# Cross attention as two products with prepared matrices, and a new slot order in a recurrence, in an encoder layer on eight cores

## The chip, the cores and the metric

The kernel runs on all eight cores of one Trainium2 chip. Each core does the whole layer for one prompt stream of 2048 frames and for two sample streams of 32 frames, 2112 tokens of 1024 features; nothing is exchanged between cores. The metric is the device time in microseconds of the slowest core. TensorE is called PE in the rows, VectorE DVE, ScalarE ACT, GpSimd POOL, SyncE SP.

## What is computed

One layer: a gated FFN at half weight, a mixing block (half of the channels through a causal convolution, half through a gated linear recurrence with 4 heads), attention over 256 memory tokens, a second gated FFN, a final norm. Every block has an RMS norm in front and a residual add behind. What the change touches:

```python
def hgrn_chunk(s0, q, k, v, logf):            # one chunk of 64 tokens
    g_cum = jnp.cumsum(logf, axis=1)
    q_dec, k_dec = q * jnp.exp(g_cum), k * jnp.exp(-g_cum)
    a = tril(einsum('bthk,bshk->bhts', q_dec, k_dec))
    o = einsum('bhts,bshv->bthv', a, v) + einsum('bthk,bhkv->bthv', q_dec, s0)
    ...                                       # s1 from s0 and the chunk
# o goes through a norm per head, times silu(gate), then W_out

def mem_kv(mem, g, wk, wv):                   # k and v are outputs too
    m = rms_norm(mem, g)
    return m @ wk, m @ wv                     # 256 tokens, 4 heads of 256

def mem_attend(h, k, v, wq, wo):              # h: the normed residual stream
    q = (h @ wq).reshape(b, t, 4, 256)
    p = softmax(einsum('bthd,bmhd->bhtm', q, k) / 16)
    return einsum('bhtm,bmhd->bthd', p, v).reshape(b, t, 1024) @ wo
```

For the two sample streams k and v come from a cache.

## The kernel before

Tokens are cut into 17 tiles of 128 (the last holds the 64 sample rows), and for the FFNs into five blocks of 512, 512, 512, 384 and 192 tokens. Each engine runs its own program, written out by hand, and waits on semaphores (`w.wait_ge`); an engine never passes over a waiting instruction.

- **FFN** (`ffn`, lines 737, 748, 769 for gate, up and down): 6 groups of hidden chunks times 5 blocks are 30 items; a unit is one chunk of 128 hidden features, gate and up. Beside FFN 1 TensorE also does the memory's keys and values: 14 steps of `kv_step` (V and K in four steps each, then transposes of three key matrices), one after certain items (`KVS`). ScalarE copies each step out (`kv_evict`), SP stores it. VectorE builds the Toeplitz blocks of the convolution (`toep_build`, line 1555) after certain items (`TOEP`).
- **Convolution**, then the **recurrence** in slots u = -7 to 16 (`h_slot` in every engine's program). In a slot TensorE transposes decayed keys (`k_T`, 936), forms scores (945), projects v and gate tokens three tiles ahead (913), makes the two state products (955, bank B6, used twice), transposes y (987), projects q and f of head i = u + 7 (926), forms o (`h_o`, 973 and 976, bank B7) and the output projection (998, 1002). ScalarE copies the keys (1367), makes the logarithm and two exponentials of older heads (1372 to 1380), copies v, the gate's silu, states, and at its end squares o (1427). GpSimd makes o's roots (642, 644). VectorE multiplies them into y (1763), updates the states (U at 1778, S at 1783) and scans. The slot's head work of the samples takes four slots (i = 16 to 19).
- **Attention**, slots a = -1 to 17 (`a_slot`): scores of tile a + 1 (1072), two or three chunks of q (1013), transposes of P (1088), P times V (1105), norms, and Wo of tile a - 1 (1121). Transposes of P, of y and of normed tiles (697) share one PSUM bank. The first q chunks already stand in slots 15 and 16 of the recurrence. Projections of slots rotate through three banks; `GSEQ` lists their order, and `group_bank` waits for the engine that empties a bank.
- **FFN 2** and the final norm.

SP's queue carries loads and stores of activations, GpSimd's the weights with a cast from f32 to bf16. Between FFN 1 and the attention the residual stream lies in DRAM (`x1d`, `x2d`) and comes back by `x2_load`.

Of the kernel before, what the change touches and what calls it, by code (L numbers as in the profile page):

```python
# [6 lines left out]
F32 = mybir.dt.float32  # L7
# [6 lines left out]
KC = 8  # L14
# [36 lines left out]
def build_nc():  # L51
# [20 lines left out]
    wk_d = din("wk", [D, D]); wv_d = din("wv", [D, D]); wq_d = din("wq", [D, D]); wo_d = din("wo", [D, D])  # L72
    n_ffn1 = din("n_ffn1", [D]); n_mix = din("n_mix", [D]); n_mem = din("n_mem", [D])
# [19 lines left out]
    ktd = dtmp("ktd", [3, 128, KC, NMEM], BF16)  # L93
    v0d = dtmp("v0d", [128, 2, D], BF16)

    with ExitStack() as st:
# [43 lines left out]
        def ffn_place(tag, xn, wg, wu, wd, sgo, hto):  # L140
# [8 lines left out]
                   ffn_place("f2", [8192, 0, 16384, 24576, 30720], (33792, 107520), (41984, 115712), (82944, 66560), 95232, 99328)]  # L149
        yb = [at(50176 + 4096 * i, f"yb{i}", [128, D], F32) for i in range(4)]  # L150
# [4 lines left out]
        ktst = at(TO + 4096, "ktst", [128, KC, NMEM], BF16)  # L155
        mnT = at(TO + 8192, "mnT", [128, KC, NMEM], BF16)
        wkv = at(TO + 12288, "wkv", [128, KC, D], BF16)
        kb = at(TO + 28672, "kb", [128, 2, D], BF16)
# [55 lines left out]
        wq = at(TO, "wq", [128, KC, D], BF16)  # L214
        wo = at(TO + 16384, "wo", [128, KC, D], BF16)
# [5 lines left out]
        KT = [at(0, "KT0", [128, KC, NMEM], BF16), at(50176, "KT1", [128, KC, NMEM], BF16), at(54272, "KT2", [128, KC, NMEM], BF16)]  # L221
        Vt = [at(4096, "Vt0", [128, 2, D], BF16), at(58368, "Vt1", [128, 2, D], BF16), at(62464, "Vt2", [128, 2, D], BF16)]
        xgA = [at(33792 + 8192 * i, f"xgA{i}", [128, KC, 512], BF16) for i in range(2)]
        xgAS = at(24576, "xgAS", [128, KC, 64], BF16)
        qT = [at(8192 + 8192 * i, f"qT{i}", [128, KC, 512], BF16) for i in range(2)]
        qTS = at(25600, "qTS", [128, KC, 64], BF16)
        PnT = [at(26624 + 2048 * i, f"PnT{i}", [128, 8, 128], BF16) for i in range(2)]
        Pf = [at(66560 + 4096 * i, f"Pf{i}", [128, 4, NMEM], F32) for i in range(2)]
        Pn = [at(74752 + 2048 * i, f"Pn{i}", [128, 4, NMEM], BF16) for i in range(2)]
        oT = [at(78848 + 2048 * i, f"oT{i}", [128, KC, 128], BF16) for i in range(2)]  # L230
# [11 lines left out]
        GBANK = [B1, B2, B3]  # L242
        pg, pu, pd = [B1, B2], [B3, B4], [B5, B6, B7]
# [7 lines left out]
        l_mem = sem("l_mem"); l_wkv = sem("l_wkv"); l_ck = sem("l_ck")  # L251
# [5 lines left out]
        l_wq = sem("l_wq"); l_wo = sem("l_wo"); l_kv0 = sem("l_kv0"); l_kvs = sem("l_kvs"); l_cvs = sem("l_cvs")  # L257
        l_x2 = [sem(f"l_x2{i}") for i in range(4)]

        t_kvo = [sem("t_kvo0"), sem("t_kvo1")]; t_kv = sem("t_kv")  # L260
# [32 lines left out]
        for gi_, b_ in ITEMS:  # L293
# [5 lines left out]
        KVS = {7: 0, 8: 1, 9: 2, 10: 3, 12: 4, 13: 5, 14: 6, 15: 7, 16: 8, 17: 9, 19: 10, 20: 11, 22: 12, 23: 13}  # L299
        TOEP = {17: [6], 18: [7], 19: [8], 20: [9], 21: [10], 22: [11], 23: [12],  # L300
                24: [0, 1], 25: [2, 3], 26: [4, 5], 27: [13, 14], 28: [15]}
# [3 lines left out]
        for u_ in range(-7, 17):  # L305
            if 0 <= u_ + 3 <= 16:
                GSEQ += [("v", u_ + 3), ("g", u_ + 3)]
            if 0 <= u_ + 7 <= 19:
                GSEQ += [("q", u_ + 7), ("f", u_ + 7)]
            if u_ in (15, 16):  # L310
                GSEQ += [("aq", 4 * (u_ - 15) + c_) for c_ in range(4)]
            if 0 <= u_ <= 16:
                GSEQ += [("out", 2 * u_), ("out", 2 * u_ + 1)]
        QPLAN = {0: [(1, 0), (1, 1), (1, 2)], 1: [(1, 3), (1, 4), (1, 5)], 2: [(1, 6), (1, 7)]}
        for a_ in range(3, 15):
            b_ = 2 + (a_ - 3) // 4
            QPLAN[a_] = [(b_, 2 * ((a_ - 3) % 4)), (b_, 2 * ((a_ - 3) % 4) + 1)]
        for a_ in range(-1, 18):
            GSEQ += [("aq", 8 * b_ + c_) for b_, c_ in QPLAN.get(a_, [])]
            if 1 <= a_:  # L320
                GSEQ += [("wo", 2 * (a_ - 1)), ("wo", 2 * (a_ - 1) + 1)]
# [5 lines left out]
        ANORM = {-1: [6, 7], 1: [8, 9], 2: [10, 11], 3: [12], 4: [13], 5: [14], 6: [15], 7: [16]}  # L327


        def xg_h(i):  # L330
            hb = i // 4
            return (xgH[hb % 2], 512) if hb < 4 else (xgS, 64)


        def sp(e):
# [26 lines left out]
            for s in range(4):  # L362
                mt, dh = s // 2, s % 2
                w.wait_ge(s_kve, s + 1)
                e.dma_start(out=mv_out[mt * 128:(mt + 1) * 128, dh * 512:(dh + 1) * 512], in_=kvo[s % 2][:]).then_inc(t_kvo[s % 2], 16)
            e.dma_start(out=v0d, in_=kb[:]).then_inc(t_kv, 16)
            for s in range(4, 8):
                mt, dh = (s - 4) // 2, s % 2
                w.wait_ge(s_kve, s + 1)
                e.dma_start(out=mk_out[mt * 128:(mt + 1) * 128, dh * 512:(dh + 1) * 512], in_=kvo[s % 2][:]).then_inc(t_kvo[s % 2], 16)  # L370
            for i in range(3):
                w.wait_ge(s_kve, 10 + 2 * i)
                e.dma_start(out=ktd[i], in_=ktst[:]).then_inc(t_kv, 16)
# [76 lines left out]
            def x2_load(b):  # L450
                e.dma_start(out=xres[:, 4 * b:4 * b + 4, :],
                            in_=x2d[b * 512:(b + 1) * 512, :].rearrange("(t p) d -> p t d", p=128)).then_inc(l_x2[b], 16)

            for u in range(1, 17):
# [6 lines left out]
                if u == 9:  # L461
                    w.wait_ge(s_grp, made("g", 11))
                    e.dma_start(out=KT[0][:], in_=ktd[0]).then_inc(l_kv0, 16)
                    e.dma_start(out=Vt[0][:], in_=v0d).then_inc(l_kv0, 16)
                if u == 13:
                    w.wait_ge(s_grp, made("f", 19))
                    x2_load(0)
                if u == 14:
                    w.wait_ge(s_grp, made("g", 16))
                    x2_load(1)  # L470
# [13 lines left out]
            e.dma_start(out=xres[:, 12:14, :], in_=x2d[1536:1792, :].rearrange("(t p) d -> p t d", p=128)).then_inc(l_x2[3], 16)  # L484
            w.wait_ge(s_yy, 17)
            for i in range(2):
                e.dma_start(out=KT[1 + i][:], in_=ktd[1 + i]).then_inc(l_kvs, 16)
            w.wait_ge(s_grp, made("out", 33))
            x2_load(2)
# [15 lines left out]
        def pool(e):  # L505
# [48 lines left out]

            e.memset(mhalf[:], -0.5).then_inc(s_mh, 1)
# [7 lines left out]
            e.dma_start(out=wkv[:], in_=wv_d.rearrange("(k p) f -> p k f", p=128)).then_inc(l_wkv, 16)  # L563
# [3 lines left out]
            ffn_group(0, v1, 2)  # L567
            ffn_group(0, v1, 3)
            w.wait_ge(s_kvd, 4)
            e.dma_start(out=wkv[:], in_=wk_d.rearrange("(k p) f -> p k f", p=128)).then_inc(l_wkv, 16)  # L570
            ffn_group(0, v1, 4)
            for i in range(2):
                w.wait_ge(s_kvd, 10 + 2 * i)
# [1477 lines left out]
```

## Time and profile before

| | us |
|---|---|
| median of 3 runs (lowest, highest) | 1691.06 (1689.99, 1691.43) |
| span of the profiled execution, slowest core | 1692.0 |
| FFN 1, to the first matmul of the convolution | 548.8 |
| convolution and slots -7 to -2 | 199.8 |
| slots -1 to 8 | 129.3 |
| slots 9 to 16 | 124.3 |
| attention | 185.8 |
| FFN 2 and final norm | 504.0 |

The bounds are the starts of the first matmul of each stage on TensorE in the profile of the slowest core. TensorE's matmuls overlap: a row of 8 has a length that ends with the last one's latency, so the distance from start to start is the throughput. A bracket behind a row is the engine's idle time in front of it and what ended that. Times of rows count from the span's start.

### The profile page before, as it was taken

To read this page: it belongs to the slowest core of one execution; us is meant where nothing else is said; L and a number is where in the kernel's file an instruction comes from. 1 tells how busy PE (TensorE), PEld (TensorE's weight loads), DVE (VectorE), ACT (ScalarE), POOL (GpSimd) and SP (SyncE) were. 2 spreads that over 40 slices of the span, in tenths; PEclk is the share of its full clock that TensorE was granted. 3 is DMA by queue.
4 is the path that set the end of the run, shared out by engine and by line. 5 is a ranking of instruction groups with operands and counts; after the bars stand their busy time and mean duration, and the time that the engine had idled before them with its cause. 6 is when DMAs were issued, how large, how long until landed. Compare 5 with 4: busy or idle time off the path is not lost.

```text
span 1692.0 us, 26691 instructions; the slowest of 8 cores (1681.5 to 1692.0 us)
## 1 busy us (share of the span) xinstructions
PE 1530.8 (90%) x9252; PEld 803.2 (47%) x9396; DVE 848.3 (50%) x1286; ACT 559.6 (33%) x1087; POOL 199.0 (12%) x312
## 2 busy tenths in 40 slices
PE   4899999999999678789998678888999999999996
PEld 2454544444545345644444345555455454444543
DVE  2454334444557556446665435566453434453447
ACT  4431111111122333487765536543531111111133
POOL 4210000000000210311111111010310000000012
PEclk9999999999999899899998789998999999999998
DMA  9925033543313852472222340041504020431014
GB/s 191 219 49 88 7 50 69 94 75 56 57 57 125 167 99 75 139 117 88 107 106 92 133 137 1 13 54 23 75 14 75 1 38 1 75 56 20 1 50 156
DMA packets 81394, 129.11 MB, mean 76 GB/s; under 512 B 15195, under 2 KB 52955, under 8 KB 80241
## 3 DMA queue, kind: packets, MB, share of 16 engines
q0 software_dynamic: 47248, 52.58, 21.5%
q1 hardware_dynamic: 34017, 74.83, 13.0%
q8 instruction: 79, 1.29, 0.3%
q14 instruction: 50, 0.41, 0.1%
HBM read 143.74 MB, written 34.00 MB: 105 GB/s over the span
## 4 chain that ended last, share of the span: by engine, by line
PE 82%; DVE 4%; issue 4%; ACT 4%; DMA 3%; SPq 1%; POOL 1%; DVEq 0%; POOLq 0%; ACTq 0%
PE ps_ta L737 9%; PE ps_tc L748 9%; PE ps_tb L737 9%; PE ps_td L748 9%; PE ps_tg L769 6%; PE ps_tf L769 6%; PE ps_te L769 6%; DMA sb_wu_f<-w1u 2%; PE ps_tT L697 2%; PE ps_tc L913 2%; PE ps_ta L913 1%; PE ps_ta L1121 1%; PE ps_tb L926 1%; PE ps_tc L1013 1%; PE ps_tc L926 1%
## 5 line engine op out<-in xcount | busy, mean ns | idle before, releaser
L1250 ACT ACTIVATE sb_sg_f<-ps_ta 128x512 f32<-128x512 f32 (+2 forms) x110 | 57.5, 523 | 403.1 <-PE ps_ta L737 401.8
L1582 DVE TENSOR_TENSOR sb_hT_f<-sb_sg_f,ps_tc 128x512 bf16<-128x512 f32 (+2 forms) x110 | 65.4, 594 | 237.9 <-PE ps_tc L748 226.5
L737 PE MATMUL ps_ta<-sb_xnT_f,sb_wg_f 128*128 128x512 bf16 (+2 forms) x866 | 176.9, 346 | 6.4 <-ACT sb_xnT_f L1201 4.1
L748 PE MATMUL ps_tc<-sb_xnT_f,sb_wu_f 128*128 128x512 bf16 (+2 forms) x875 | 175.7, 343 | 2.5 <-DMA sb_wu_f<-w1u 1.9
L1582 DVE TENSOR_TENSOR sb_hT_f<-sb_sg_f,ps_td 128x512 bf16<-128x512 f32 (+2 forms) x110 | 65.3, 594 | 219.2 <-PE ps_td L748 219.2
L748 PE MATMUL ps_td<-sb_xnT_f,sb_wu_f 128*128 128x512 bf16 (+2 forms) x869 | 174.3, 341 | 0.6
L737 PE MATMUL ps_tb<-sb_xnT_f,sb_wg_f 128*128 128x512 bf16 (+2 forms) x859 | 173.8, 341 | 1.1
L1250 ACT ACTIVATE sb_sg_f<-ps_tb 128x512 f32<-128x512 f32 (+2 forms) x110 | 57.4, 522 | 218.5 <-PE ps_tb L737 216.2
L769 PE MATMUL ps_tg<-sb_wd_f,sb_hT_f 128*128 128x512 bf16 (+1 forms) x485 | 127.1, 379 | 2.7 <-DVE sb_xres L1622 1.8
L769 PE MATMUL ps_tf<-sb_wd_f,sb_hT_f 128*128 128x512 bf16 (+1 forms) x490 | 128.0, 379 | 1.3 <-DVE sb_xres L1622 0.3
L769 PE MATMUL ps_te<-sb_wd_f,sb_hT_f 128*128 128x512 bf16 (+1 forms) x486 | 127.5, 379 | 1.8 <-DVE sb_xres L1622 1.0
L697 PE MATMUL ps_tT<-sb_idb,sb_xnb 128*128 128x128 bf16 (+1 forms) x560 | 46.7, 232 | 83.8 <-DVE sb_xnb L1544 47.6
L737 PEld LDWEIGHTS ps_ta<-sb_xnT_f,sb_wg_f 128*128 128x128 bf16 x880 | 83.0, 99 | 82.6 <-issue 12.4
L748 PEld LDWEIGHTS ps_tc<-sb_xnT_f,sb_wu_f 128*128 128x128 bf16 x880 | 84.0, 98 | 77.9 <-issue 5.6
L748 PEld LDWEIGHTS ps_td<-sb_xnT_f,sb_wu_f 128*128 128x128 bf16 x880 | 83.5, 98 | 72.3
L737 PEld LDWEIGHTS ps_tb<-sb_xnT_f,sb_wg_f 128*128 128x128 bf16 x880 | 83.3, 98 | 71.8
L1544 DVE SCALAR_TENSOR_TENSOR sb_xnb<-sb_xres,sb_rstd,sb_gb 128x1024 bf16<-128x1024 f32 (+1 forms) x68 | 88.3, 1302 | 41.3 <-POOL sb_rstd L525 28.9
L1622 DVE SCALAR_TENSOR_TENSOR sb_xres<-ps_tf,sb_xres 128x512 f32<-128x512 f32 (+1 forms) x136 | 93.7, 689 | 21.9 <-DVE sb_xres L1622 11.0
L1622 DVE SCALAR_TENSOR_TENSOR sb_xres<-ps_te,sb_xres 128x512 f32<-128x512 f32 (+1 forms) x136 | 93.7, 689 | 21.8 <-PE ps_te L769 10.8
L1622 DVE SCALAR_TENSOR_TENSOR sb_xres<-ps_tg,sb_xres 128x512 f32<-128x512 f32 (+1 forms) x136 | 93.6, 688 | 21.3 <-PE ps_tg L769 11.9
L1196 ACT ACTIVATE sb_sqj<-sb_xres 128x1024 bf16<-128x1024 f32 (+1 forms) x85 | 90.1, 1060 | 35.2 <-DVE sb_xres L1622 23.3
L522 POOL TENSOR_SCALAR sb_ss<-sb_ss 128x1 f32<-128x1 f32 (+1 forms) x85 | 40.3, 474 | 485.5 <-ACT sb_sqj L1196 484.0
(286 smaller groups left out, 2055.3 us busy)
## 6 DMA issues: line engine op xcount, KB each, us to landing
sb_xres<-x1d SPq DMA_DIRECT2D x16, 512.0 KB, 3.3
y_out<-sb_yb SPq DMA_DIRECT2D x16, 512.0 KB, 2.7
x2d<-sb_xres SPq DMA_DIRECT2D x14, 512.0 KB, 2.6
sb_xres<-x_in SPq DMA_DIRECT2D x3, 2048.0 KB, 21.4
x1d<-sb_xres SPq DMA_DIRECT2D x3, 2048.0 KB, 6.7
sb_xres<-x2d SPq DMA_DIRECT2D x3, 2048.0 KB, 9.3
sb_wd_f<-w1d POOLq DMA_DIRECT2D x5, 1024.0 KB, 10.7
sb_wd_f<-w2d POOLq DMA_DIRECT2D x5, 1024.0 KB, 9.1
```

The lines of the kernel that those rows point to most:

```text
L522: e.tensor_scalar(out=ss[0:rows, t:t + 1], in0=ss[0:rows, t:t + 1], scalar1=EPS, scalar2=None, op0=ALU.add).then_inc(s_ms, 1)
L697: mm = e.transpose(out=BF[:, k * 128:k * 128 + rows], in_=xnb[n % 2][0:rows, k * 128:(k + 1) * 128], identity=idb[0:rows, 0:rows])
L737: mm = e.matmul(pg[u % 2][:, 0:n], lhsT=wgs[s][:, k, fi * 128:(fi + 1) * 128], rhs=xnT[b][:, k, :], start=(k == 0), stop=(k == KC - 1))
L748: mm = e.matmul(pu[u % 2][:, 0:n], lhsT=wus[s][:, k, fi * 128:(fi + 1) * 128], rhs=xnT[b][:, k, :], start=(k == 0), stop=(k == KC - 1))
L769: mm = e.matmul(pd[d % 3][0:rows, :], lhsT=hT[i % 2][:, fi, ti * 128:ti * 128 + rows], rhs=wds[s][:, fi, dh * 512:(dh + 1) * 512], start=( ...
L913: mm = e.matmul(bank[0:rows, :], lhsT=lhs, rhs=win[part][:, k, :], start=(k == 0), stop=(k == KC - 1))
L926: mm = e.matmul(bank[:, 0:n], lhsT=win[part][:, k, h * 128:(h + 1) * 128], rhs=xg[:, k, 0:n], start=(k == 0), stop=(k == KC - 1))
L1196: e.activation(out=sqj[0:rows, :], in_=xres[0:rows, t, :], func=AF.Square, scale=1.0 / 32.0, accum_out=ss[0:rows, t:t + 1]).then_inc(s_sq, 1)
L1250: e.activation(out=sg[u % 2][:, 0:n], in_=pg[u % 2][:, 0:n], func=AF.Silu).then_inc(s_sg, 1)
L1544: e.scalar_tensor_tensor(out=xnb[n % 2][0:rows, :], in0=xres[0:rows, t, :], scalar=rstd[0:rows, t:t + 1], in1=gb[0:rows, :], op0=ALU.mult, ...
L1582: e.tensor_tensor(out=hT[i % 2][:, fi, 0:n], in0=sg[u % 2][:, 0:n], in1=pu[u % 2][:, 0:n], op=ALU.mult).then_inc(s_h, 1)
L1622: e.scalar_tensor_tensor(out=xres[0:rows, t, dh * 512:(dh + 1) * 512], in0=pd[d % 3][0:rows, :], scalar=0.5, in1=xres[0:rows, t, dh * 512: ...
```

## The change

**Memory side.** With M_h = Wq_h K_h^T and W_h = V_h Wo_h per head, the prompt's scores are h M and its output is P W: two products of 1024 by 1024 per tile instead of q, scores, P times V and Wo. `kv_step` grows from 14 to 48 steps and moves from between items into the units (`KVU`, one or two steps per unit of FFN 1). Steps 12 to 27 make M, 28 to 43 make W; results go through three staging buffers `mst` to DRAM, and come back on SP's queue once the convolution is through. Weights of these steps are loaded in halves (`wh_load`) on GpSimd's queue. The samples keep q, K and V; Wq and Wo are loaded behind the recurrence for them alone. Toeplitz blocks: two after each of the items 22 to 29.

**Recurrence.** `h_slot` of each engine has a new order, and the samples' four heads are one head step (i = 16). From slot 11 on it also carries norms, scores, softmax and output of attention tiles 0 to 3, and the scores of tile 4. The attention's own slots are then a = 4 to 16. FFN 2's buffers move.

```diff
-        TOEP = {17: [6], 18: [7], 19: [8], 20: [9], 21: [10], 22: [11], 23: [12],
-                24: [0, 1], 25: [2, 3], 26: [4, 5], 27: [13, 14], 28: [15]}
+        for first, units, per in ((0, range(32, 36), 1), (4, range(41, 45), 1), (8, (45, 46), 1), (10, (47, 48), 1),
+                                  (12, range(50, 58), 2), (28, range(61, 69), 2), (44, (69, 70), 1), (46, (75, 76), 1)):
+            for n_, u_ in enumerate(units):
+                KVU[u_] = [first + per * n_ + x_ for x_ in range(per)]
+        TOEP = {i_: [2 * (i_ - 22), 2 * (i_ - 22) + 1] for i_ in range(22, 30)}
...
             def kv_step(s):
                 w.wait_ge(s_xTc, NBMIX)
                 w.wait_ge(s_kve, s)
...
+                elif s < 28:
+                    hf, il, hh = (s - 12) // 8, ((s - 12) % 8) // 2, s % 2
+                    for hl in range(2):
+                        for cc in range(2):
+                            c = 2 * (2 * hh + hl) + cc
+                            mm = e.matmul(B0[:, hl * 256:(hl + 1) * 256], lhsT=wh[hf][:, c, il * 128:(il + 1) * 128],
+                                          rhs=KTb[:, c, :], start=(cc == 0), stop=(cc == 1))
                 else:
+                    dh, j = (s - 28) // 8, (s - 28) % 8
+                    for cc in range(2):
+                        c = 2 * (j // 2) + cc
+                        mm = e.matmul(B0[:, :], lhsT=VTb[:, c, (j % 2) * 128:(j % 2) * 128 + 128], rhs=wh[dh][:, c, :],
+                                      start=(cc == 0), stop=(cc == 1))
...
             def kv_evict(s):
...
+                    w.wait_ge(t_ms[x % 3], 16 * (x // 3))
+                    e.copy(out=mst[x % 3][:], in_=B0[:, :]).then_inc(s_kve, 1)
...
             def h_o(t):
...
                 for h in range(4):
                     e.matmul(B7[0:rows, h * 128:(h + 1) * 128], lhsT=ATm[t % 2][0:rows, h, 0:rows],
-                             rhs=vtm[t % 4][0:rows, h * 128:(h + 1) * 128], start=True, stop=False)
+                             rhs=vtm[t % 4][0:rows, h * 128:(h + 1) * 128], start=(h == 0), stop=False)
+                for h in range(4):
                     for c in range(2):
                         mm = e.matmul(B7[c * cl:(c + 1) * cl, h * 128:(h + 1) * 128],
                                       lhsT=qd[b % 2][:, h, lo + c * cl:lo + (c + 1) * cl], rhs=Sc[c][:, h, :],
-                                      start=False, stop=True)
+                                      start=False, stop=(h == 3))
```

TensorE's slot of the recurrence afterwards (a = u - 13, t = u + 1):

```python
k_T(t); h_scores(t); h_tokens("v", 2, u + 3)
if a >= -1: scores(a + 1, 0)
h_state(t, 0); h_tokens("g", 3, u + 3)
if a >= 0: p_T(a)
if a >= -1: scores(a + 1, 1)
h_state(t, 1); h_head("q", 0, i); h_yT(u); h_head("f", 1, i)
for x in ANT.get(a, []): att_T(x)            # waits for VectorE's copy of y: s_hTc
h_out(u, 0); h_out(u, 1); h_o(t)
if a >= 0: attn_o(a, 0); attn_o(a, 1)
```

ScalarE's: squares of o(u), key copy, v copy, exponentials of P, gate, copy of P, state copies, q, f, logarithm of the same head i = u + 7, exponentials of head u + 6, copy of a normed tile, squares of attention tiles (from slot 10 on). VectorE's: output residual of the tile before, mask, attention residual, q and k of head u + 5, maximum, y, state 0, maximum, normalization, the copy of y (before the scan and state 1 from slot 10 on), scan, state 1, f, scaling of attention tiles, normalization, output residual, attention residual.

The slot of the attention afterwards: `scores(a + 1, 0)`, `p_T(a)`, `scores(a + 1, 1)`, a norm, `attn_o(a, 0)`, `attn_o(a, 1)`; slot 9 has the samples' q, slot 16 their P times V and Wo.

## Rows read from the trace of the kernel before

**Rows 1.** Stretches: us, each engine's busy us (instructions), PE clock, DMA share, GB/s

```profile
748.60:877.90 129.30, 127.53 (x765) 62.05 (x781) 84.84 (x153) 92.35 (x200) 14.62 (x30) 1.00 0.30 102
877.90:1002.20 124.30, 98.44 (x605) 48.83 (x611) 58.39 (x118) 65.42 (x153) 22.09 (x38) 0.85 0.36 115
1002.20:1188.00 185.80, 156.47 (x1197) 94.83 (x1218) 109.94 (x169) 89.24 (x226) 17.51 (x31) 0.94 0.17 32
...
sum 1692.00, PE 1530.77 PEld 803.22 DVE 848.25 ACT 559.61 POOL 198.97; mean PE 255.13 PEld 133.87 DVE 141.38 ACT 93.27 POOL 33.16
```

**Rows 2.** Timeline of PE, two attention slots: start us, us, engine line op out<-in, count

```profile
1024.00 0.61 PE L697 MATMUL ps_tT<-sb_idb,sb_xnb 128*128 128x128 bf16 x8 [1.56 <-ACT sb_PnT L1481]
...
1099.96 0.60 PE L1072 MATMUL ps_td<-sb_KT,sb_qT 128*128 128x256 bf16 x4
...
1100.83 1.89 PE L1013 MATMUL ps_tb<-sb_xgA,sb_wq 128*128 128x512 bf16 x7
1102.56 0.61 PE L1088 MATMUL ps_tT<-sb_idb,sb_Pn 128*128 128x128 bf16 x8
1103.01 1.89 PE L1013 MATMUL ps_tc<-sb_xgA,sb_wq 128*128 128x512 bf16 x8
...
1109.08 0.60 PE L1072 MATMUL ps_td<-sb_KT,sb_qT 128*128 128x256 bf16 x4
```

**Rows 3.** Timeline of PE, slots 9 and 14 of the recurrence

```profile
885.29 0.22 PE L973 MATMUL ps_tg<-sb_vtm,sb_ATm 128*128 128x128 bf16 x1 [1.72 <-ACT sb_Sb L1399]
...
887.97 1.91 PE L1002 MATMUL ps_ta<-sb_xres,sb_ymhT 128*128 128x512 bf16 x4
...
956.46 1.01 PE L697 MATMUL ps_tT<-sb_idb,sb_xnb 128*128 128x128 bf16 x8 [5.11 <-DVE sb_ymhT L1791]
```

**Rows 4.** Stores of `mk_out` during FFN 1 (256 KB each): issue to landing

```profile
DMA to landing us min/median/max: 2.0/4.5/7.4
```

**Rows 5.** Timeline of DVE at the end of FFN 1

```profile
545.84 1.28 DVE L1555 TENSOR_TENSOR sb_toep<-sb_wl,sb_sel 128x1088 bf16<-128x1088 bf16 x1
```

**Rows 6.** DMA issues: out<-in, queue, count, KB each, median us to landing

```profile
sb_xres<-x2d SPq DMA_DIRECT2D x3, 2048.0 KB, 9.3
```

**Rows 7.** Timeline of PE, slot 5 of the recurrence

```profile
824.94 0.39 PE L936 MATMUL ps_td<-sb_idb,sb_kd 128*128 128x128 bf16 x4
...
833.39 0.22 PE L973 MATMUL ps_tg<-sb_vtm,sb_ATm 128*128 128x128 bf16 x1
...
834.73 1.04 PE L998 MATMUL ps_ta<-sb_xres,sb_ymc 128*128 128x512 bf16 x4
...
838.19 0.39 PE L936 MATMUL ps_td<-sb_idb,sb_kd 128*128 128x128 bf16 x4
```

**Rows 8.** Timeline of ACT, DVE and POOL in the same slot

```profile
826.08 1.28 ACT L1372 ACT_TABLE_LOAD   x1
826.27 1.12 DVE L1763 SCALAR_TENSOR_TENSOR sb_ymh<-ps_tg,sb_rso,sb_sgh 128x128 bf16<-128x128 f32 x4
...
827.37 0.63 ACT L1372 ACTIVATE sb_gc<-sb_fgt 128x512 f32<-128x512 f32 x1
...
827.90 0.68 DVE L1778 TENSOR_TENSOR sb_Ut<-sb_Sst,ps_tf 128x512 f32<-128x512 f32 x1
...
834.16 0.59 ACT L1413 ACTIVATE sb_fgt<-ps_tc 128x512 f32<-128x512 f32 x1
...
834.90 0.28 ACT L1427 ACTIVATE sb_ojk<-ps_tg 128x128 bf16<-128x128 f32 x1
...
836.21 0.23 POOL L642 TENSOR_SCALAR sb_rso<-sb_osum 128x4 f32<-128x4 f32 x1 [7.36 <-ACT sb_ojk L1427]
...
836.58 1.04 POOL L644 TENSOR_TENSOR sb_rso<-sb_rso,sb_mhalf 128x4 f32<-128x4 f32 x1
```

**Rows 9.** Costliest groups of the page: shapes, count, busy us, mean ns, idle before

```profile
L1544 DVE SCALAR_TENSOR_TENSOR sb_xnb<-sb_xres,sb_rstd,sb_gb 128x1024 bf16<-128x1024 f32 (+1 forms) x68 | 88.3, 1302 | 41.3 <-POOL sb_rstd L525 28.9
...
L1196 ACT ACTIVATE sb_sqj<-sb_xres 128x1024 bf16<-128x1024 f32 (+1 forms) x85 | 90.1, 1060 | 35.2 <-DVE sb_xres L1622 23.3
```

## What the change does to the time: the prediction

> **What bounds the kernel now.** I read the busy time by stage first, then single slots of TensorE's timeline, then the other engines' timelines inside the same slots. TensorE is busy 1530.8 of 1692.0 us, so a stage is either full of matmuls or has a hole to name [rows 1]. In the recurrence's early slots (-1 to 8) it is full: 127.5 of 129.3 us at a granted clock of 1.00. In its last slots (9 to 16) it is busy 98.4 of 124.3 us at 0.85, and in the attention 156.5 of 185.8 us at 0.94 [rows 1]. The holes lie there. One matmul of 512 columns takes 0.216 us (eight in 1.73), eight of 128 columns take 0.45, and I take 256 columns at the same rate, 0.108 [rows 2]: all TensorE work is priced so.
>
> An attention slot without a norm is 8 score matmuls 0.87, two q chunks 3.46, the transposes of P 0.45, P times V 0.90, Wo 3.46: 9.14, and the trace has 9.12 from score to score [rows 2]. With a norm it is longer by more than the norm's 0.45, because norm and P share the transpose bank: TensorE idles 1.56 us for the copy of P [rows 2]. In the recurrence's end it waits 1.72 us for a state copy, and the output projection behind it then runs at the lower level, four matmuls in 1.91 instead of 1.03 us, and once 5.11 us for one VectorE copy [rows 3].
>
> **The change, part by part**, against the span of 1692.0 us (the median of the runs is 0.9 below it).
>
> *The matrices, in FFN 1.* Per request group of the prompt: M = Wq K^T is 16 steps of four 256-column matmuls, 64 x 0.108 = 6.9 us; VWo 16 steps of two 512-column ones, 32 x 0.216 = 6.9; 16 more transposes 0.9 [rows 2]. TensorE is full there, so all 14.8 us lie on the path. On top come waits. A step needs the copy of the step before; where the item is the narrow one (192 columns, some 0.66 us per product) it is not hidden. And each result goes out through three staging buffers: stores of the same kind landed after 2.0 to 7.4 us [rows 4]. Two steps per unit of 4.3 us (3.46 + 0.87) allow 6.5 us for three buffers, hardly enough. Waits: 0 to 13 us, I take 4, since the median landing of 4.5 fits in wide units and not in narrow ones. Term: **+19** (15 to 28). ScalarE's extra copies hide under products of 1.73 us; without that cover each would cost its 0.6 us.
>
> *Toeplitz blocks.* They now end two items later, four of them in the last two items, where one stood: up to 3 x 1.28 us of VectorE between the last residuals and the first norm of the convolution [rows 5]. TensorE has 3.5 us of products before it needs that norm, and the norm already came late. **+3** (0 to 4).
>
> *Loads.* The two matrices (4 MB) go out on SP's queue before the loads of block 2. A 2 MB load lands after 9.3 us [rows 6], so block 2 would come 0 to 4 us late at slot 1: **+1**. Wq and Wo move behind the recurrence. They compete there with the load of tiles 8 to 11, which slot 4 of the attention needs within some 11 us of its issue: 9.3 alone, up to twice that beside them. 0 to 7, I take **+3**, below.
>
> *The early slots.* A slot is now 13.25 us, start to start [rows 7]. The product that forms o alternates per head between full and half-width matmuls, four times 0.33, 1.34 us in all [rows 7]; grouped it should take about 0.68 (four at 0.056, four pairs at 0.06, two switches of 0.1). That takes 0.66 off: 12.6 us of work. But o now stands last in the slot, and a loop closes through its wait: o, four squares 1.15, root 0.23 and 1.04, y 1.12, the subtraction U 0.68 [rows 8], with four hand-overs of some 0.15. U frees the bank of the second state product, 4.9 us after o; TensorE is there after 4.4. Also the logarithm and exponentials of the next head now precede the squares on ScalarE: after f its tanh and a VectorE step, 0.6 each, a table load 1.28 and three functions of 0.6 [rows 8], against 4.1 us of TensorE work from f to the end of o, so the squares start 0.3 later still. Loop: 5.2 + 0.33 + 1.73 + 0.23 + 1.73 + 3.46 + 0.68 = 13.35. The h_o gain is eaten: ten slots x 0.1 = **+1** (-6, if the loop closes in time, to +8).
>
> Here a rule bears. In the trace the logarithm starts 1.29 us after the start of its 1.28 us load [rows 8], so a load costs its own length. The Trainium skill, "ScalarE: Activation LUTs", section "What ACT_TABLE_LOAD costs", counts a drain beside the 1283 ns, about 2.66 us for a switch; it would add its drain to the loop in every slot. The sum goes by the row.
>
> *Slots 9 to 16, which now hold attention tiles 0 to 3.* Work by the prices above: 11.0, 9.1, 9.6, 13.0, 16.9, 13.3, 13.3, 11.5, sum 97.7. Waits: 0.7 per slot for U in 9 to 11. Before slot 11 the squares of tiles 0 and 1, 1.06 us and a read each, stand ahead of o's squares on ScalarE, and the norm of tile 0 is scaled (1.30) behind both state updates of that same slot [rows 9]: some 7 us. In 12 to 16 the norm's transposes wait until VectorE has copied y out of the shared bank, which stands behind a maximum (0.7) and a normalization (1.0) of the attention tile: 2 to 2.5 us each, 11 in all. That makes 118; each hole of this size costs up to 1.7 us more at the lower clock level, as rows 3 show; I add 7. **125** (113 to 138), against 124.3: +1.
>
> *Attention tiles 4 to 15 and the samples.* A slot is two products with M 3.46, transposes 0.45 and 0.45, two with VWo 3.46: 7.82, and the copy of P now has a product of 1.73 between it and the norm. ScalarE has per slot two copies, four exponentials and a square, some 5.1 us, VectorE some 6.5: both under 7.8, in an order that lets them follow. Nine plain slots 70.4, slot 9 with the samples' q 9.7, slots 14 and 15 with FFN norms and the narrow last scores 14.9, the samples' end 5.2: 100, with 2 for waits and the 3 of the load 105, against 185.8: **-80** (-88 to -68).
>
> Sum: 19 + 3 + 1 + 1 + 1 - 80 = -55. 1692.0 - 55 = 1637, less 0.9: **1636**, own range 1618 to 1656. FFN 2 does the same work; its weights are asked for six slots ahead.
>
> **Rivals.**
> 1. *The tail holds cheaply.* If y's copy and the norms interleave without holes, slots 9 to 16 cost their 98 + 6 and the early slots win 0.6 each: -21 -7, 1608 to 1618. For it: both engines are at 60% there. Against: strict order on VectorE.
> 2. *Holes at the lower clock.* Slots 11 to 16 at 1.2 GHz for their projections, 3.5 us each: 6 x 3.5 = +21, 1657. For it: rows 3 show just that after 1.72 us. Against: 1.56 us in the attention did not do it.
> 3. *The attention slot becomes one of ScalarE and VectorE,* 9.1 instead of 7.8 us, as every score half now has its own maximum, exponentials and normalization: 12 x 1.3 = +16, 1652.
> 4. *A table load holds ScalarE for twice its row.* +1.28 in eleven slots' loop and in four more loads of slots 11 to 13: +19, 1655. The rule quoted above says it; the row contradicts.
> 5. *It doesn't fill the holes.* Only the columns change: per tile 0.87 + 0.90 saved, 16 x 1.77 = 28, less 19 added: 1683.
> 6. *Slower.* The loop of o is the bound of all 18 slots. If the squares on ScalarE come 4 us later than I reckon, since the logarithm waits for a VectorE step that stands behind y's copy and the second state update, each slot is 4 us longer: +72, 1708. It decides from 55 / 18 = 3.1 us a slot. Against: from the end of f TensorE has 4.1 us, and VectorE's chain before that step is over some 0.5 us earlier.
>
> **How the numbers follow.** Forecast 0.54, rivals 1 to 6: 0.14, 0.12, 0.10, 0.02, 0.04, 0.04. The range from 1610 to 1664 takes in most of rival 1 and all of 2 to 4 and leaves out 5, 6 and a remainder. A measurement here tells 0.2% (3.4 us) from no change. Faster 0.95, same 0.01, slower 0.04.
>
> **What would show it.** FFN 1 should end 15 to 28 us later than before, with idle before the 256-column steps named after their copy if the stores bind. Early slots at 13.0 to 13.6, with a wait of the second state product for U; if they are 12.6, the loop is shorter than I say. In slots 11 to 16 TensorE waits for y's copy before a norm. Attention slots at 7.8 to 8.0 at clock 1.00. Wrong would be most of all a stage that stands still for a load I thought landed, or a loop over 14 us.

## The result, and the profile after

The changed kernel takes 1667.5 to 1669.9 us, 0.987 of the time before (95% interval 0.9851 to 0.9889): 22 us less. The forecast was 1636, and its range ended at 1664. The direction was right and the size was not: from one profiled span to the other, 1692.0 to 1668.3, 23.7 us are gone, and 31 of the 55 that the sum had promised are missing. In some executions two or four cores of a die ran part of the program at the lower clock, which no edit explains (in the profiles of e5 and e6 slots -1 to 8 took 156 instead of 138 us on two cores); where that stretches a ratio or an interval below, the verdict rests on the medians of the stages instead.

The same stretches as in [rows 1], now of the kernel after, on its slowest core (FFN 1; convolution and slots -7 to -2; slots -1 to 8; slots 9 to 16; attention; FFN 2):

```profile
0.00:564.60 564.60, 531.17 (x2917) 269.06 (x2918) 246.27 (x351) 144.27 (x244) 56.85 (x93) 0.99 0.50 99
564.60:779.40 214.80, 155.04 (x1373) 95.11 (x1373) 109.18 (x153) 88.19 (x118) 39.11 (x50) 0.86 0.41 94
779.40:917.50 138.10, 126.05 (x780) 60.74 (x780) 86.72 (x153) 91.72 (x191) 15.39 (x27) 0.98 0.33 112
917.50:1050.30 132.80, 110.85 (x728) 54.22 (x725) 80.27 (x161) 70.43 (x179) 21.00 (x39) 0.91 0.30 101
1050.30:1164.20 113.90, 102.40 (x721) 53.76 (x719) 73.41 (x136) 64.24 (x151) 14.81 (x31) 0.94 0.57 96
1164.20:1668.30 504.10, 487.19 (x2614) 243.46 (x2612) 239.87 (x346) 104.13 (x184) 48.66 (x75) 0.99 0.24 47
```

| stage | before | after | difference | forecast |
|---|---|---|---|---|
| FFN 1 | 548.8 | 564.6 | +15.8 | +19 |
| convolution, slots -7 to -2 | 199.8 | 214.8 | +15.0 | +4 |
| slots -1 to 8 | 129.3 | 138.1 | +8.8 | +1 |
| slots 9 to 16 | 124.3 | 132.8 | +8.5 | +1 |
| attention | 185.8 | 113.9 | -71.9 | -80 |
| FFN 2 | 504.0 | 504.1 | +0.1 | 0 |

The misses behind FFN 1 are holes on TensorE. They show in the brackets of its timeline, and each can be followed on the timeline of the engine that it waits for.

**The end of the convolution.** TensorE's three waits there, first in the kernel before, then in the one after:

```profile
728.03 1.01 PE L794 MATMUL ps_tg<-sb_idb,sb_yh 128*128 128x128 bf16 x8 [5.12 <-ACT sb_ymc L1320]
...
739.89 0.34 PE L794 MATMUL ps_tg<-sb_idb,sb_yh 16*128 16x16 bf16 x8 [0.89 <-ACT sb_ymc L1320]
...
748.60 0.38 PE L936 MATMUL ps_td<-sb_idb,sb_xres 128*128 128x128 bf16 x4 [0.93 <-ACT sb_cvo L1356]
```

```profile
748.76 1.01 PE L867 MATMUL ps_tg<-sb_idb,sb_yh 128*128 128x128 bf16 x8 [10.42 <-ACT sb_ymc L1420]
...
765.07 0.36 PE L867 MATMUL ps_tg<-sb_idb,sb_yh 16*128 16x16 bf16 x8 [6.48 <-ACT sb_ymc L1420]
...
779.43 0.58 PE L1012 MATMUL ps_td<-sb_idb,sb_xres 128*128 128x128 bf16 x4 [4.83 <-ACT sb_cvo L1456]
...
795.92 0.38 PE L1031 MATMUL ps_tf<-sb_vtm,sb_kdT 64*128 64x128 bf16 x4 [3.76 <-ACT sb_kdT L1480]
796.23 3.55 PE L988 MATMUL ps_ta<-sb_xres,sb_xgH 128*128 128x512 bf16 x8
```

The first three waits of the second list are 21.73 us, those of the first 6.94: 14.8 of the 15.0 that the stage grew by. ScalarE in the kernel after, ahead of the first of these copies:

```profile
740.16 0.59 ACT L1520 ACTIVATE sb_fgt<-ps_tb 128x512 f32<-128x512 f32 x1
741.48 1.28 ACT L1522 ACT_TABLE_LOAD   x1 [0.73 <-DVE sb_fgt L1896]
742.77 0.63 ACT L1522 ACTIVATE sb_gc<-sb_fgt 128x512 f32<-128x512 f32 x1
743.31 0.61 ACT L1528 ACTIVATE sb_eg<-sb_gc 128x512 f32<-128x512 f32 x1
744.01 0.63 ACT L1530 ACTIVATE sb_gc<-sb_gc 128x512 f32<-128x512 f32 x1
744.66 1.28 ACT L1420 ACT_TABLE_LOAD   x1
745.96 2.66 ACT L1420 ACTIVATE sb_ymc<-ps_tg,sb_clb,sb_clg 128x512 bf16<-128x512 bf16 x2
```

In the new order a slot of ScalarE ends with the logarithm of the head whose f it has just read, so it waits for VectorE's step on that f, loads a table, does three functions and loads the table back. The copy of y that TensorE waits for stands behind all of it. In the kernel before, the slot ended with f, the copy came next, and the logarithm waited for the next slot. The row of 3.76, in slot 0, is the same thing once more: slot -1 has no output projection behind f to cover the chain. The eight matmuls behind that wait ran at the lower level, 3.55 instead of 1.89 us.

**The early slots.** TensorE in slot 5, from the key transposes to those of the next slot, then ScalarE at its end, then GpSimd's root (the kernel after):

```profile
849.20 0.40 PE L1012 MATMUL ps_td<-sb_idb,sb_kd 128*128 128x128 bf16 x4
...
854.75 0.38 PE L1031 MATMUL ps_tf<-sb_vtm,sb_kdT 64*128 64x128 bf16 x4 [0.88 <-DVE sb_Ut L1875]
...
862.20 0.39 PE L1050 MATMUL ps_tg<-sb_vtm,sb_ATm 128*128 128x128 bf16 x4
862.52 0.41 PE L1054 MATMUL ps_tg<-sb_Sb,sb_qd 128*64 128x128 bf16 x8
862.87 0.40 PE L1012 MATMUL ps_td<-sb_idb,sb_kd 128*128 128x128 bf16 x4
```

```profile
859.06 0.60 ACT L1520 ACTIVATE sb_fgt<-ps_tc 128x512 f32<-128x512 f32 x1 [0.31 <-PE ps_tc L1002]
860.39 1.28 ACT L1522 ACT_TABLE_LOAD   x1 [0.73 <-DVE sb_fgt L1896]
861.68 0.63 ACT L1522 ACTIVATE sb_gc<-sb_fgt 128x512 f32<-128x512 f32 x1
862.22 0.61 ACT L1528 ACTIVATE sb_eg<-sb_gc 128x512 f32<-128x512 f32 x1
862.93 0.63 ACT L1530 ACTIVATE sb_gc<-sb_gc 128x512 f32<-128x512 f32 x1
863.46 0.26 ACT L1465 ACTIVATE sb_ojk<-ps_tg 128x128 bf16<-128x128 f32 x1
```

```profile
851.46 1.25 POOL L692 TENSOR_TENSOR sb_rso<-sb_rso,sb_mhalf 128x4 f32<-128x4 f32 x1
```

The slot starts at 849.20 and the next at 862.87: 13.67 us, where [rows 7] had 13.25. o takes 0.67 us now (862.20 to 862.87), as reckoned, and the squares start 0.59 us behind it. The wait for U is there, 0.88 us.

**Slots 9 to 16.** TensorE's long waits in slots 11 and 12 and the projection behind the second:

```profile
946.53 0.58 PE L1031 MATMUL ps_tf<-sb_vtm,sb_kdT 64*128 64x128 bf16 x4 [3.40 <-ACT sb_kdT L1480]
...
954.96 1.01 PE L753 MATMUL ps_tT<-sb_idb,sb_xnb 128*128 128x128 bf16 x8 [4.01 <-DVE sb_xnb L1643]
955.76 1.91 PE L1077 MATMUL ps_tc<-sb_xres,sb_ymc 128*128 128x512 bf16 x4
...
972.61 0.61 PE L753 MATMUL ps_tT<-sb_idb,sb_xnb 128*128 128x128 bf16 x8 [2.00 <-DVE sb_ymhT L1888]
```

Slots 13 to 16 have the same wait for y's copy, of 1.39, 2.44, 2.44 and 1.10 us. After all of these but the second 2.44, in slot 15, some matmuls run at the lower level: four of 512 columns in 1.91 instead of 1.03 us.

**The attention.** Its slots are 7.80 us, as reckoned, but one takes 18.89. In that slot, ScalarE, then TensorE:

```profile
1067.99 1.06 ACT L1291 ACTIVATE sb_sqj<-sb_xres 128x1024 bf16<-128x1024 f32 x1 [11.12 <-DMA sb_xres<-x2d]
...
1069.05 0.99 ACT L1583 COPY sb_PnT<-ps_tT 128x1024 bf16<-128x1024 bf16 x1
```

```profile
1070.30 1.01 PE L753 MATMUL ps_tT<-sb_idb,sb_xnb 128*128 128x128 bf16 x8 [8.10 <-ACT sb_PnT L1583]
1071.10 3.62 PE L1196 MATMUL ps_tc<-sb_vwo,sb_PnT 128*128 128x512 bf16 x8
```

DMA issues of that stretch (out<-in, queue, count, KB, us to landing):

```profile
sb_wq<-wq POOLq DMA_DIRECT2D x1, 2048.0 KB, 24.9
sb_xres<-x2d SPq DMA_DIRECT2D x1, 2048.0 KB, 20.8
...
```

The load of tiles 8 to 11 was asked for at 1047.0, 2.0 us behind that of Wq, and landed after 20.8 us, not 9.3 [rows 6]. TensorE is named a wait for P's copy, but ScalarE stood in front of that copy with the square of tile 8, which waits for the load. TensorE stood still for 8.10 us; most of the other 3 of the slot's excess are the products behind the wait, at the lower level (the first eight in 3.62 instead of 1.89 us).

**FFN 1** is the miss in the other direction. Its new steps (groups by shape, idle time ahead of them last):

```profile
L778 PE MATMUL ps_tT<-sb_KTb,sb_wh 128*128 128x256 bf16 x64 | 9.6, 272 | 0.7 <-ACT sb_mst L1320 0.7
L784 PE MATMUL ps_tT<-sb_wh,sb_VTb 128*128 128x512 bf16 x32 | 9.5, 379 | 0.2 <-ACT sb_mst L1320 0.2
```

The waits for the copies into the three staging buffers are 0.9 us in all, where 4 were reckoned.

### The profile page after: what moved, and what is told of

Same layout as the page of the kernel before. It is cut to its first block, busy times and chain, and to the rows that moved or that the text cites. A ratio compares the mean times of both kernels' runs of the same rounds, so it can differ in the third digit from the quotient of the medians.

```text
span 1668.3 us, 26350 instructions; the slowest of 8 cores (1661.6 to 1668.3 us)
## 1 busy us (share of the span) xinstructions
PE 1512.7 (91%) x9124; PEld 776.3 (47%) x9124; DVE 835.7 (50%) x1298; ACT 563.0 (34%) x1067; POOL 195.8 (12%) x315
## 4 chain that ended last, share of the span: by engine, by line
PE 77%; DVE 6%; DMA 5%; issue 4%; ACT 4%; SPq 2%; POOL 2%; DVEq 0%; ACTq 0%; POOLq 0%
PE ps_ta L808 9%; PE ps_tb L808 9%; PE ps_tc L821 9%; PE ps_td L821 9%; PE ps_tg L844 6%; PE ps_tf L844 6%; PE ps_te L844 6%; DMA sb_wu_f<-w1u 2%; PE ps_tT L753 2%; DMA sb_xres<-x2d 1%; PE ps_tc L1196 1%; PE ps_tc L1002 1%; SPq L441 1%; PE ps_tb L1002 1%; PE ps_ta L885 1%
## 5 line engine op out<-in xcount | busy, mean ns | idle before, releaser
L844 PE MATMUL ps_te<-sb_wd_f,sb_hT_f 128*128 128x512 bf16 (+1 forms) x496 | 129.3, 379 | 1.0 <-DVE sb_xres L1719 0.4
L1719 DVE SCALAR_TENSOR_TENSOR sb_xres<-ps_te,sb_xres 128x512 f32<-128x512 f32 (+1 forms) x136 | 93.6, 688 | 23.7 <-PE ps_te L844 12.3
L1719 DVE SCALAR_TENSOR_TENSOR sb_xres<-ps_tg,sb_xres 128x512 f32<-128x512 f32 (+1 forms) x136 | 93.6, 688 | 23.6 <-PE ps_tg L844 13.8
L558 POOL TENSOR_SCALAR sb_ss<-sb_ss 128x1 f32<-128x1 f32 (+1 forms) x85 | 36.3, 426 | 528.6 <-ACT sb_sqj L1291 527.8
```

The source lines that it names most:

```text
L558: e.tensor_scalar(out=ss[0:rows, t:t + 1], in0=ss[0:rows, t:t + 1], scalar1=EPS, scalar2=None, op0=ALU.add).then_inc(s_ms, 1)
L844: mm = e.matmul(pd[d % 3][0:rows, :], lhsT=hT[i % 2][:, fi, ti * 128:ti * 128 + rows], rhs=wds[s][:, fi, dh * 512:(dh + 1) * 512], start=( ...
L1719: e.scalar_tensor_tensor(out=xres[0:rows, t, dh * 512:(dh + 1) * 512], in0=pd[d % 3][0:rows, :], scalar=0.5, in1=xres[0:rows, t, dh * 512: ...
```

## The experiments

All are edits of the changed kernel, but for one of the kernel before. The stages are medians over the eight cores of a profile, between the first matmuls named above:

| kernel | FFN 1 | conv. to slot -2 | slots -1 to 8 | 9 to 16 | attention | ratio to before (95%) |
|---|---|---|---|---|---|---|
| before | 546.6 | 198.1 | 129.3 | 123.5 | 185.7 | |
| after | 563.4 | 214.3 | 138.2 | 132.9 | 111.6 | 0.987 (0.985 to 0.989) |
| e1 | 562.8 | 198.9 | 140.2 | 132.7 | 111.5 | 0.988 (0.980 to 0.996) |
| e2 | 561.7 | 212.1 | 138.2 | 132.9 | 101.5 | 0.983 (0.978 to 0.988) |
| e3 | 563.0 | 213.8 | 129.1 | 124.6 | 112.0 | 0.985 (0.975 to 0.995) |
| e4 | 562.7 | 214.2 | 139.5 | 127.9 | 111.7 | 0.985 (0.983 to 0.987) |
| e5 | 561.8 | 214.3 | 138.2 | 122.8 | 111.3 | 0.995 (0.993 to 0.996) |
| e6 | 563.2 | 213.6 | 138.2 | 115.4 | 101.8 | 0.977 (0.973 to 0.982) |
| e7 | 562.9 | 198.4 | 125.2 | 107.3 | 103.1 | 0.950 (0.949 to 0.951) |
| e8 | 544.5 | 198.9 | 123.1 | 114.6 | 182.6 | 0.990 (0.989 to 0.992) |
| e9 | 564.0 | 211.2 | 138.2 | 132.8 | 101.5 | 0.982 (0.980 to 0.984) |
| e10 | 564.5 | 198.5 | 139.1 | 131.1 | 108.6 | 0.979 (0.977 to 0.981) |

**e1: the convolution's copies ahead of the logarithm.**

ScalarE's slot is cut into `h_slot` up to the tanh of f, `h_log` from the logarithm on, and `h_end`, the work for attention tiles; slots -3 and -2 are changed like -4.

```diff
             h_slot(-4)
             ymc_out(3, 0)
             cvo_copy(0)
             ymc_out(3, 1)
+            h_log(-4)
...
             for u in range(-1, 17):
                 h_slot(u)
+                if u == -1:
+                    key_copy(1)
+                h_log(u)
+                h_end(u)
```

`key_copy(1)` is the copy of tile 1's keys, taken out of slot 0.

> The changed kernel, with ScalarE's logarithm and exponentials of slots -4 to -2 behind the convolution's copies (and in slot -1 behind the key copy of tile 1) instead of ahead of them. Theory A: the convolution's end is late because these copies stand behind a logarithm that now waits for VectorE's step on the same head; the waits of 10.42, 6.48 and 4.83 us on TensorE fall to about 5, 1 and 1, the stage from the convolution's first product to slot -1 goes from 214.8 to about 200 us, slot 0 from 18.0 to 14 or 15, the whole by 15 to 20 us. Theory B: something else that moved (the later scans and keys on VectorE) ends there as late; the stage stays above 210 us.

Theory A for the stage: 198.9, as long as before the change. Not for slot 0, which became 20.0 instead of 18.0 us. Its wait of 3.76 us for the key copy is gone, and TensorE ran into the wait for U, which the lower level had hidden in the kernel after (slot 0 of e1):

```profile
782.77 0.58 PE L1031 MATMUL ps_tf<-sb_vtm,sb_kdT 64*128 64x128 bf16 x4 [4.51 <-DVE sb_Ut L1893]
783.28 3.60 PE L1002 MATMUL ps_tb<-sb_xgH,sb_xres 128*128 128x512 bf16 x8
...
787.09 2.66 PE L1002 MATMUL ps_tc<-sb_xgH,sb_xres 128*128 128x512 bf16 x8
```

The squares of o still stood behind the same chain. The hole moved and grew by 0.75 us, and the lower level behind it lasted longer: 3.60 and 2.66 us for products of 1.89, where in the kernel after only the first was slow, with 3.55. Closing one end of a hole moved it to where it cost more.

**e10: the same without the key copy.**

```diff
             for u in range(-1, 17):
                 h_slot(u)
+                h_log(u)
+                h_end(u)
```

> The changed kernel, with ScalarE's logarithm and exponentials of slots -4 to -2 behind the convolution's copies, and nothing else (the key copy of tile 1 stays where it was). Theory A (the copies' order alone made the convolution's end late, and the 20.0 us of slot 0 in the first run came from the early key copy, which let TensorE run into the wait for U a slot too early): the stage takes 198 to 201 us, slot 0 again 18.0 us, the whole 14 to 16 us less. Theory B (moving the logarithms itself lengthens slot 0): slot 0 stays at 19.5 us or more.

The stage takes 198.5, so the copies' order alone accounts for it. The ratio, 0.979, also holds 3.0 us of the attention, which the table under e9 explains. Slot 0 took 18.0 us on two cores and 18.8 to 19.0 on six: mostly the early key copy had made the 20.0. The wait is the same on a core of either kind (3.76 us on core 1, 3.75 on core 0), but on core 0 the lower level lasts longer behind it: its first two products of eight take 3.60 and 2.37 us, on core 1 3.36 and 1.90. Why it lasts longer there stays open.

**e2: the samples' loads behind the load of tiles 8 to 11.**

```diff
-            e.dma_start(out=wq[:], in_=wq_d.rearrange("(k p) f -> p k f", p=128)).then_inc(l_wq, 16)
...
             for a in range(4, 12):
+                if a == 5:
+                    e.dma_start(out=wq[:], in_=wq_d.rearrange("(k p) f -> p k f", p=128)).then_inc(l_wq, 16)
...
                 for t in SQA.get(a, []):
                     att_root(t)
```

> The changed kernel, with the loads of Wq, the samples' V and Wo asked for behind the root of tile 8, so that they no longer run beside the load of tiles 8 to 11. Theory A: that load takes 20.84 us because four others share the DMA engines; alone it lands after 9 to 11 us, ScalarE's wait for it shrinks from 11.1 to about 1 us and attention slot 5 from 18.9 to 8 to 9 us; the whole is 9 to 11 us shorter. Theory B: the load is slow by itself or the slot waits for something else; slot 5 stays above 16 us.

Theory A: the attention is 10.1 us shorter, and the slot of 18.89 us is one of 7.80.

**e9: the same loads, only 1.73 us behind it.**

```diff
             w.wait_ge(t_S, 48)
+            w.wait_ge(s_grp, made("wo", 6))
             e.dma_start(out=wq[:], in_=wq_d.rearrange("(k p) f -> p k f", p=128)).then_inc(l_wq, 16)
...
-            w.wait_ge(s_grp, made("out", 33))
```

> The changed kernel, with the loads of Wq, the samples' V and Wo asked for by GpSimd one product (1.73 us) after the load of tiles 8 to 11 instead of 2 us before it; they still run beside it. Theory A (the order of asking decides: a load that is asked first goes ahead of those behind it, as the 9.2 to 13.2 us in the kernel with the projection's halves suggest, where it was asked 1.4 us ahead of them): it lands after 9 to 13 us, attention slot 5 falls from 18.9 to 8 to 11 us. Theory B (loads in flight together share, whoever came first): it still takes 17 to 21 us, slot 5 stays above 15 us.

The slowest core's DMA issues in e9:

```profile
sb_xres<-x2d SPq DMA_DIRECT2D x1, 2048.0 KB, 12.2
sb_wq<-wq POOLq DMA_DIRECT2D x1, 2048.0 KB, 22.1
...
```

All of them are in flight together as before, and the load lands after 12.2 us there and after 8.8 on another core; the attention is 101.5, as in e2. The order of asking decides. Other edits shifted it by chance, and over the cores of all these profiles the landing follows it:

| the load of tiles 8 to 11 is asked for | in | lands after, us |
|---|---|---|
| 2.0 us behind Wq's | after, 8 cores | 19.0 to 21.2 |
| 2.0 us behind | e10, 3 cores | 17.2 to 20.7 |
| 0.3 us behind | e10, 5 cores | 11.6 to 17.3 |
| 1.4 us ahead | e6, 8 cores | 9.2 to 13.5 |
| 2.3 us ahead | e9, 8 cores | 8.8 to 12.5 |
| 12 us ahead, alone | e2, 8 cores | 7.8 to 9.2 |

It is more than a head start. If the two queues had shared evenly while both had work, the load, 7.8 to 9.2 us alone, would have taken 16 to 18 us behind the others and 13 to 16 us when asked 2.3 us ahead (an estimate from the last row): in the kernel after it took longer behind them, and in e9 less ahead of them. Through which queue or engine the order takes effect was not tried.

**e3: o early, its squares and root ahead of the logarithm.**

TensorE, then ScalarE; GpSimd takes the root of o(u + 1) instead of o(u) at the same place in its loop.

```diff
                     h_head("f", 1, i)
+                if tile:
+                    h_o(t)
                 for x in ANT.get(a, []):
                     att_T(x)
                 if u >= 0:
                     h_out(u, 0)
                     h_out(u, 1)
-                if tile:
-                    h_o(t)
```

```diff
-                if u >= 0:
-                    o_squares(u)
...
                 h_slot(u)
+                if u + 1 <= 16:
+                    o_squares(u + 1)
+                h_log(u)
+                h_end(u)
```

> The changed kernel, with the product that forms o ahead of the output projection, and its squares (ScalarE) and root (GpSimd) ahead of the logarithm and exponentials of the same slot. Theory A: the loop f, tanh, logarithm, exponentials, squares, root, y, U, second state product is what makes an early slot 13.67 us; cut open, a slot is TensorE's work, 12.6 to 12.9 us, and slots -1 to 8 take 129 to 131 instead of 138.1 us. Theory B: another loop (VectorE's strict order around y and U) holds the slot at 13.3 us or more.

**e4: o early alone.** Only TensorE's part of that diff.

> The changed kernel, with only TensorE's product of o moved ahead of the output projection; squares and root stay where they are. Theory A (the squares wait for the logarithm and exponentials in front of them, not for o): an early slot stays at 13.5 to 13.7 us. Theory B (the late place of o on TensorE makes the slot long): 12.6 to 13.0 us, as with the squares moved too.

Slots -1 to 8 of e3 and of e4, one core each:

```profile
777.90:907.00 129.10, 125.71 (x781) 60.63 (x782) 84.97 (x152) 91.82 (x199) 14.91 (x29) 0.97 0.34 120
```

```profile
778.90:918.30 139.40, 126.15 (x780) 60.57 (x781) 85.62 (x152) 91.66 (x191) 16.62 (x27) 0.98 0.32 111
```

An early slot is 12.7 us in e3 and 13.8 in e4. So the place of o on TensorE is worth nothing alone in these slots: the squares stand behind the logarithm, and the loop goes through f. Cut open on ScalarE and GpSimd, the slot is TensorE's work. In slots 9 to 16 both gained (8.3 and 5.0 us); what e4 won there was not followed.

**e5: the norms of tiles 0 and 1 early.**

```diff
-        SCA[-2] = [0, 1]
+        SCA[-3], SCA[-2] = [0], [1]
...
                     e.copy(out=Sb[(2 * t + 1) % 3][:], in_=Sst[:]).then_inc(s_Sb, 1)
+                if a == -3:
+                    att_squares(a)
...
-                att_squares(a)
+                if a != -3:
+                    att_squares(a)
```

> The changed kernel, with the squares of attention tiles 0 and 1 moved from the end of slot 10 into its middle on ScalarE (behind the first state copy), their roots ahead of the samples' copy on GpSimd, and the scaling of tile 0 from slot 11 into slot 10 on VectorE. Theory A: slot 11 is long (21.2 us) because o's squares stand behind these two squares (a wait of 3.40 us on TensorE) and because the scaling stands behind both state updates (4.01 us); without both, slot 11 takes 13 to 15 us and slot 10 at most 1 us more; the whole is 6 to 8 us shorter. Theory B: the next wait in the chain takes their place and slot 11 stays above 18 us.

Theory A, and more: slot 11 takes 12.9 instead of 21.2 us, slot 12 15.1 instead of 16.9, the stage 10.1 less.

**e6: work put into the wait for y.**

```diff
+                if late:
+                    h_out(u, 0, 0)
+                    h_out(u, 1, 0)
                 for x in ANT.get(a, []):
                     att_T(x)
-                if u >= 0:
-                    h_out(u, 0)
-                    h_out(u, 1)
+                for dh in range(2):
+                    if u >= 0 and not late:
+                        h_out(u, dh, 0)
+                    if u >= 0:
+                        h_out(u, dh, 1)
```

Part 0 of `h_out` is the products with `ymc`, part 1 those with y; `late` means u >= 11.

> The changed kernel, with the convolution's half of both output projections (eight products, 1.73 us, which need no y) ahead of the norm's transposes in slots 11 to 16; the halves with y stay behind them. Theory A: in slots 11 to 16 TensorE stands still for VectorE's copy of y out of the shared bank (4.01, 2.00, 1.39, 2.44, 2.44 and 1.10 us) and then runs at the lower clock; with 1.73 us of work put into each wait, slots 9 to 16 take 120 to 125 instead of 132.8 us. Theory B: these halves have to wait for their own banks (the gate's or the exponentials' read), so little moves and the slots stay above 129 us.

Theory A undervalued it: 115.4, so 17.5 us less from 1.73 us of work a slot. Slots 9 to 16 on one core:

```profile
914.90:1030.30 115.40, 102.12 (x729) 50.92 (x726) 79.92 (x161) 69.99 (x179) 19.70 (x38) 0.99 0.34 117
```

Against the row of the same stage after the change (132.80, busy 110.85, clock 0.91), idle time fell by 8.7 us, from 21.95 to 13.28, and busy time by another 8.7 for the same work. About half of the gain goes with the clock, back at 0.99.

**e8: the kernel before, with the grouped o alone.** The diff is that of `h_o` in the section on the change.

> The kernel before with one part of the change alone: the product that forms o takes its four full-width matmuls first and its eight half-width ones behind them. Theory A: an early slot of 13.25 us is TensorE's work there, so the regrouping is worth 0.6 to 0.7 us a slot, 17 slots, 9 to 11 us in all (the slot becomes 12.6). Theory B: the wait of the second state product for U closes as soon as TensorE is faster, and a slot stays at 13.0 us or more, the whole within 5 us of the kernel before.

0.990, 16 us of 1689 less, with an early slot of 12.6 us: theory A for the slot, and more in slots 9 to 16 than it said (114.6 against 123.5; that part was not followed). The edit also moves the start and stop flags of the matmuls; no run changes the order or the flags alone. This one edit gives three quarters of what the whole change gives.

**e7: all together.** The edits of e1, e2, e3 and e5, the halves of e6 from slot 10 on and ahead of o, and in slot 0 y and the first state ahead of the keys on VectorE:

```diff
-                if 0 <= u + 5 <= 16:
+                if u != 0 and 0 <= u + 5 <= 16:
                     h_qkd(u + 5)
...
                     h_state(t, 0)
+                if u == 0:
+                    h_qkd(u + 5)
```

> The changed kernel with all of these edits: ScalarE's logarithms behind the convolution's copies, the later loads, the early product of o with its squares and root, the early norms of tiles 0 and 1, and the convolution's halves of the projection ahead of o from slot 10 on; in slot 0 y and the first state update come ahead of the decayed keys on VectorE. Theory A (the holes are separate and their gains add): stages of 563, 199, 125 to 128, 108 to 114, 101.5 and 500 us, a span of 1597 to 1606 us, 0.945 to 0.950 of the kernel before. Theory B (the holes feed each other, and closing one opens the next): above 1620 us.

Slots -1 to 8 and 9 to 16 of its slowest core:

```profile
763.50:888.70 125.20, 122.55 (x780) 59.60 (x781) 84.97 (x153) 94.52 (x203) 15.15 (x30) 1.00 0.36 123
888.70:996.60 107.90, 101.82 (x726) 51.16 (x725) 79.80 (x161) 68.92 (x172) 18.27 (x33) 0.98 0.37 124
```

1605.2 us in the median, 0.950 of the kernel before: in the range of theory A. But the gains do not all add: in slots 9 to 16 those of e3, e5 and e6 alone sum to 35.9 us, and together they give 25.6, as they close in part the same holes. Slot 0 takes 13.2 us, where e3 had 17.3; y ahead of the keys was not run alone. It is 84 us faster than the kernel before (0.050 of 1689), and 62 of them (0.987 less 0.950) come from the order of work and of the loads, with the matrices as they are.

## Why the prediction was wrong, step by step

- **FFN 1, +19 (15 to 28): +15.8.** The 14.8 of work fits the rest; the waits for the copies into the staging buffers were 0.9 instead of 4. The mis-sized term was the 4, taken from a median landing of 4.5 us.
- **Toeplitz blocks and loads, +3 and +1: nothing.** From the convolution's first product to that of slot -7 the stage took 138.4 us before and 137.2 after (133 to 140 over the cores of both), and slot 1, where block 2 was to be late, takes 13.67 us like the slots behind it.
- **The end of the convolution: not in the sum, +15.** This is the step that failed outright. The moved logarithm was weighed against o's squares in a full slot, and only there. Of a moved step every queue behind it counts: in slots -4 to -2 the next work of ScalarE was the copies that TensorE waits for. e10 shows that this order is the whole of it.
- **Early slots, +1: +8.8.** In slots 1 to 8 the mechanism was right and one term small. From o's end to the second state product the sum had 5.2 us; from 849.20 to 854.75 it is 5.55, since the squares start 0.59 behind o, where the sum had a hand-over of 0.15 and 0.3 more, and GpSimd's power took 1.25 us, not 1.04. That makes 13.67 for 13.35, 0.42 a slot more than before, 3.7 in these eight slots with one of 14.02. Slot -1 adds 0.8. The largest part, 4.3, is slot 0, 18.0 for 13.8 us: the sum took it for an ordinary slot and had no wait for the key copy in it. Rival 6 named this loop; it needed 3.1 us a slot and got 0.42.
- **Slots 9 to 16, +1 (113 to 138): +8.5.** The waits were well placed: 3.40 and 4.01 us in slot 11 for the "some 7", 9.4 us for y's copy where 11 stood. All waits are 21.95 us where the sum had 20. Too small were the work (97.7, against 102.1 busy in e6 at clock 0.99, which also counts the latency of the last product before a hole) and the price of the lower clock (7, against the 8.7 that e6 won back). Rival 2, which put 21 us on top of the 7, was far too much.
- **Attention, -80: -71.9.** A slot is 7.80 against 7.82 reckoned, so rival 3, a slot of ScalarE and VectorE, didn't happen. The load's contention was put at 3, with bounds of 0 to 7, and cost 11.1 (18.89 - 7.80). The upper bound failed in two ways: the load took 20.8 us, more than twice 9.3, and its first reader is ScalarE's square, 9.9 us after the request, where the sum had some 11. And the bounds had no term for the lower clock behind the wait.
- **Table loads, rival 4.** In slot 5 the logarithm starts 1.29 us after the start of its load, as in [rows 8]. The Trainium skill, "ScalarE: Activation LUTs", section "What ACT_TABLE_LOAD costs", counts a drain beside the load; in this row none stands between the two, and the measurement decides. What hurt was a wait of 0.73 us for VectorE in front of the load, and the loads' place in the queue.

The misses add: 11.0 + 7.8 + 7.5 + 8.1 + 0.1 - 3.2 = 31.3 us, which is the 1668.3 measured less the 1637 forecast.

## What to carry to other kernels

When an engine's order changes, walk through the slots at the start and the end of the loop as well as a full one, and write down for each what now stands behind the moved step and who waits for it. A hole of two microseconds on TensorE was worth more than its own length here: work put into it won back clock too. And of loads that run side by side, ask first for the one that is read first.

## What was not expected of the hardware

- The order of requests decided which of several loads in flight was slow: the same 2 MB took 19.0 to 21.2 us (the kernel after) when it was asked for 2.0 us behind a 2 MB load of another queue, and 8.8 to 12.5 us (e9) when it was asked for 2.3 us ahead of it.
- Removing the wait for the key copy in slot 0 made the slot 1.0 to 2.0 us longer (20.0 in e1 against 18.0 to 19.0 in e10): TensorE waited 4.51 instead of 3.75 us, one step later, and the two products behind took 3.60 and 2.66 us instead of 1.89 each.
- Grouping four full-width and eight half-width matmuls by their shape took the product of o from 1.34 to 0.67 us. In the kernel before that was worth 16 us (e8), 6 of them in slots -1 to 8, where nothing else bound the slot.
